# One expert's last turn moved between the halves of a down step, the first gather done by one-hot products, and the final norm done tile by tile

## The chip, the cores and the metric

The kernel runs on one core of a Trainium2 chip. The metric is device microseconds (us) from the start to the end of one execution. The engines are named as in the profile: PE (matrix products and transposes) with PEld (its weight loads), DVE (vector), ACT (scalar), POOL (GpSimd), and SP, which here only starts transfers. Queues that issue transfers are written SPq, ACTq and POOLq.

## The reference

The network is a two-layer trunk over 256 tokens of width 1024 in float32. Each layer has a token mixer, a cross-attention over 256 memory tokens and a channel mixer: a dense SwiGLU in layer 0, and in layer 1 eight experts, of which each token takes two. A final RMS norm ends it. The part that the change touches is this:

```python
def moe_swiglu(h, w_router, w_gu, w_down):
    logits = (t @ w_router).astype(jnp.float32)
    top_vals, top_idx = lax.top_k(logits, TOP_K)
    top_w = jax.nn.softmax(top_vals, axis=-1)
    ...
    for e in range(N_EXPERTS):
        out = out + gates[:, e:e + 1] * swiglu(t, w_gu[e], w_down[e])
...
    return rms_norm(x, final_norm_g)
```

Here `t` is 256x1024, `w_gu[e]` is 1024x7168 and `w_down[e]` is 3584x1024, so one expert has 44 MB of weights.

## The kernel before

**Splitting.** Every float32 weight goes through the chip as two float32r parts: ACT copies a piece of 128x2048 into `w_hi` (`split_hi`, L340), DVE takes `raw - w_hi` into `w_lo` (`split_lo`, L345), and PE forms hi*hi, hi*lo and lo*hi. SP streams the pieces of 1 MB into seven `raw` buffers; there are three `w_hi` and three `w_lo` buffers. So `hi` of piece q waits until PE has used piece q-3, `lo` follows `hi`, and PE follows `lo`.

**One expert** takes 42 pieces, twelve products of 512 columns each: for each of seven chunks c, four pieces of gate and up (`gate_up`, L1530 to L1532), then SiLU on ACT (`sil`, L783) and the product on DVE (`prod`, L1201), then four transposes on PE (`turn`, L1541) and the split of the result on ACT and DVE (`a_hi` L791, `a_lo` L1206), then two pieces of down (`down`, L1555 to L1557), called its halves below. `down(c-1)` stands behind `gate_up(c, 1)`. At the end of an expert stand `down(5)`, `turn(6)`, `gather` (eight transposes of the next expert's 128 token rows, L1507) and `down(6)`. Two banks hold the expert's output; ACT copies them to `y_rows` (L807) and stores them (L810) once all 42 pieces are used. Each expert works on 128 slots; the loop runs eight times.

**Routing.** Router products (L1487 to L1489), top two on DVE, ranks by five small products (L1497 to L1501), then the row numbers on DVE. POOL scatters the tokens `xn` with four indirect transfers into `x_sorted` in DRAM (L480). For the first expert ACT waits for the scatters and loads the first 128 rows into `x_rows` (L768), PE transposes them (`gather(0)`), and ACT and DVE split them into `xe_hi` and `xe_lo` (L763, L1180). For the other experts SP loads `x_rows` in the middle of the one before (L363).

**End.** When the last `y_rows` is stored (L813), POOL gathers for each tile of 128 tokens two sets of rows from `y_sorted` into `back` (L485), DVE adds them to `res` with their gate weights (L1231), and the norm of both tiles follows: squares on ACT (L522) and DVE (L840), the sum (L852), one root on ACT (L525), one reciprocal (L854), four scalings (L862), two stores (L394).

The order of each engine is written out by hand; the engines meet only in counted semaphores.

## Time and profile before

| what | value |
|---|---|
| median of three runs | 1655.53 us (1655.24 to 1656.52) |
| the profiled execution: its own time | 1653.4 us |
| its span, first to last instruction | 1651.6 us |
| busy: PE, DVE, ACT, POOL | 93%, 76%, 61%, 4% |
| experts, 656.7 to 1624.7 us | PE busy 955.4 of 968.0 us |
| from the router's splits to the first expert, 630.0 to 656.7 us | PE busy 9.0 of 26.7 us |
| from the last product to the end, 1624.7 to 1651.6 us | PE busy 0.0 of 26.9 us |

A busy PE is not PE at its peak, since the modelled end of a product (0.39 us) reaches into the next ones; the distance from start to start is the cost of one. In the rows below a timeline row has the start in us, the time of the group in us, engine, line, operation, output<-input, sizes, count, and in brackets the idle time of the engine before it with what ended that. In a row of stretches each engine has its busy time and, in parentheses, its instructions; PEclk is the granted clock as a share of 2.4 GHz.

### The profile page before, as it was taken

What the parts mean: (1) busy time and instruction counts of PE and PEld (TensorE: products, weight loads), DVE (VectorE), ACT (ScalarE), POOL (GpSimd) and SP (SyncE); (2) the same over time, 40 slices, a digit from 0 to 9 for tenths busy, and PEclk for the clock granted to TensorE, in tenths of its full rate; (3) what the DMA queues carried; (4) which work ended last, traced back from release to release, by engine and by line L of the source; (5) the groups of instructions that cost most, each with busy time, mean ns of one, the idle gap of its engine ahead of it and who ended that gap; (6) DMA issues with size and microseconds to landing.
All of it is one profiled execution on the core that took longest, in us unless ns stands there. A gap on an engine that the chain in (4) does not pass through costs nothing.

```text
span 1651.6 us, 21235 instructions
## 1 busy us (share of the span) xinstructions
PE 1530.1 (93%) x7993; PEld 1311.3 (79%) x7993; DVE 1255.1 (76%) x1005; ACT 1007.3 (61%) x858; POOL 68.2 (4%) x88
## 2 busy tenths in 40 slices
PE   6897889999898884999999999999999999999993
PEld 6895869999897773888887887887887887887882
DVE  5987554445669554888888888888888888888886
ACT  5344443433454533777777777777777777777773
POOL 3200004000020001000000000000000000000001
PEclk9998999999999897999999999999999999999997
DMA  9653339955443324899999999999999999999993
GB/s 348 207 179 118 124 119 332 318 200 179 153 154 102 117 100 153 307 368 373 374 389 351 377 390 347 390 377 359 380 384 352 394 374 352 393 371 360 390 372 114
DMA packets 211505, 476.52 MB, mean 289 GB/s; under 512 B 8098, under 2 KB 32851, under 8 KB 211457
## 3 DMA queue, kind: packets, MB, share of 16 engines
q1 hardware_dynamic: 203568, 448.82, 75.5%
q0 software_dynamic: 6304, 21.26, 3.9%
q10 hardware_dynamic: 1584, 5.77, 1.0%
q8 instruction: 33, 0.54, 0.1%
q14 instruction: 16, 0.12, 0.0%
HBM read 455.37 MB, written 20.45 MB: 288 GB/s over the span
## 4 chain that ended last, share of the span: by engine, by line
issue 60%; PE 31%; DVE 5%; ACT 1%; DMA 1%; POOL 0%; POOLq 0%; SPq 0%; DVEq 0%; ACTq 0%
PE bank L1272 6%; PE bank L1273 6%; PE bank L1274 5%; DVE z L942 1%; PE bank L1284 1%; PE bank L1286 1%; PE bank L1285 1%; DVE w_lo L345 1%; PE bank L1469 1%; PE bank L1468 1%; PE bank L1253 1%; PE bank L1470 1%; PE bank L1367 1%; PE bank L1432 1%; PE bank L1446 1%
## 5 line engine op out<-in xcount | busy, mean ns | idle before, releaser
L345 DVE TENSOR_TENSOR w_lo<-raw,w_hi 128x2048 fp32r<-128x2048 f32 (+1 forms) x422 | 960.8, 2288 | 290.2 <-ACT w_hi L340 290.1
L340 ACT ACTIVATE w_hi<-raw 128x2048 fp32r<-128x2048 f32 (+1 forms) x422 | 806.7, 1914 | 315.2 <-PE bank L1532 112.7
L1530 PE MATMUL bank<-w_hi,xe_hi 128*128 128x512 f32 x896 | 355.6, 397 | 5.4 <-DVE w_lo L345 4.8
L1532 PE MATMUL bank<-w_hi,xe_lo 128*128 128x512 f32 x896 | 350.5, 391 | 0.0
L1531 PE MATMUL bank<-w_lo,xe_hi 128*128 128x512 f32 x896 | 350.0, 391 | 0.0
L1272 PE MATMUL bank<-act_hi,w_hi 128*128 128x256 f32 x816 | 234.8, 288 | 8.2 <-issue 4.2
L1273 PE MATMUL bank<-act_lo,w_hi 128*128 128x256 f32 x816 | 233.4, 286 | 0.0
L1274 PE MATMUL bank<-act_hi,w_lo 128*128 128x256 f32 x816 | 233.1, 286 | 0.0
L1530 PEld LDWEIGHTS bank<-w_hi,xe_hi 128*128 128x128 f32 x896 | 169.0, 189 | 42.3 <-DVE w_lo L345 7.8
L1532 PEld LDWEIGHTS bank<-w_hi,xe_lo 128*128 128x128 f32 x896 | 168.9, 188 | 36.2
L1531 PEld LDWEIGHTS bank<-w_lo,xe_hi 128*128 128x128 f32 x896 | 169.1, 189 | 33.8
L1555 PE MATMUL bank<-w_hi,a_hi 128*128 128x512 f32 x448 | 175.2, 391 | 7.8 <-DVE a_lo L1206 7.8
L1557 PE MATMUL bank<-w_hi,a_lo 128*128 128x512 f32 x448 | 174.4, 389 | 0.0
L1556 PE MATMUL bank<-w_lo,a_hi 128*128 128x512 f32 x448 | 174.3, 389 | 0.0
L1272 PEld LDWEIGHTS bank<-act_hi,w_hi 128*128 128x128 f32 x816 | 159.2, 195 | 10.1 <-DVE act_lo L872 4.8
L1273 PEld LDWEIGHTS bank<-act_lo,w_hi 128*128 128x128 f32 x816 | 159.3, 195 | 0.4
L1274 PEld LDWEIGHTS bank<-act_hi,w_lo 128*128 128x128 f32 x816 | 159.1, 195 | 0.0
L1555 PEld LDWEIGHTS bank<-w_hi,a_hi 128*128 128x128 f32 x448 | 84.1, 188 | 26.9 <-DVE w_lo L345 9.7
L1557 PEld LDWEIGHTS bank<-w_hi,a_lo 128*128 128x128 f32 x448 | 84.1, 188 | 17.5
L1556 PEld LDWEIGHTS bank<-w_lo,a_hi 128*128 128x128 f32 x448 | 84.1, 188 | 17.2
L942 DVE SCALAR_TENSOR_TENSOR z<-hpad,par,z 128x256 f32<-128x256 f32 x138 | 66.6, 545 | 0.4
L783 ACT ACTIVATE sil<-bank 128x512 f32<-128x512 f32 x56 | 33.5, 599 | 39.8 <-PE bank L1532 39.8
(232 smaller groups left out, 1221.6 us busy)
## 6 DMA issues: line engine op xcount, KB each, us to landing
raw<-in_w_gu_moe_dram SPq DMA_DIRECT2D x227, 1024.0 KB, 7.4
raw<-in_w_down_moe_dram SPq DMA_DIRECT2D x112, 1024.0 KB, 7.2
raw<-in_w_gu_dense_dram SPq DMA_DIRECT2D x22, 1024.0 KB, 5.1
raw<-in_w_in_dram SPq DMA_DIRECT2D x16, 1024.0 KB, 8.4
raw<-in_w_down_dense_dram SPq DMA_DIRECT2D x11, 1024.0 KB, 5.1
x_sorted<-zeros POOLq DMA_DIRECT2D x17, 512.0 KB, 12.8
raw<-in_w_mem_kv_dram SPq DMA_DIRECT2D x8, 1024.0 KB, 6.7
raw<-in_w_out_dram SPq DMA_DIRECT2D x8, 1024.0 KB, 4.8
```

The lines of the kernel that those rows point to most:

```text
L340: nc.scalar.activation(w_hi[q % SPLIT][:, 0:n], raw[q % RAW][:, 0:n], ACT.Copy).then_inc(hi_done, 1)
L345: nc.vector.tensor_tensor(w_lo[q % SPLIT][:, 0:n], raw[q % RAW][:, 0:n], w_hi[q % SPLIT][:, 0:n].bitcast(F32), ALU.subtract).then_inc(lo_d ...
L942: ins = nc.vector.scalar_tensor_tensor(out=acc, in0=src, scalar=w, in1=acc, op0=ALU.mult, op1=ALU.add)
L1272: mm(dst, hi[:, k, cols], act_hi[:, k0 + k, :], start=begin, stop=False, skip_group_check=True)
L1273: mm(dst, hi[:, k, cols], act_lo[:, k0 + k, :], start=False, stop=False, skip_group_check=True)
L1274: ins = mm(dst, lo[:, k, cols], act_hi[:, k0 + k, :], start=False, stop=end, skip_group_check=True)
L1530: mm(dst, xe_hi[:, kk, :], hi[:, k, :], start=kk == 0, stop=False)
L1531: mm(dst, xe_hi[:, kk, :], lo[:, k, :], start=False, stop=False)
L1532: ins = mm(dst, xe_lo[:, kk, :], hi[:, k, :], start=False, stop=kk == KD - 1)
L1555: mm(bank[4 + o][:, :], ah, hi[:, k, w], start=begin, stop=False)
L1556: mm(bank[4 + o][:, :], ah, lo[:, k, w], start=False, stop=False)
L1557: ins = mm(bank[4 + o][:, :], al, hi[:, k, w], start=False, stop=end)
```

## The change

Three edits and what goes with them.

1. In every expert `turn(6)` now stands between the two halves of `down(5)`. ACT and DVE take their part of the split (`a_hi`, `a_lo`) ahead of the last weight piece of the expert.
2. ACT splits the third piece of the next expert before it copies out `y_rows`, not after the store.
3. The first expert's tokens come from `xn` in SBUF. ACT and DVE split `xn` into `tok_hi` and `tok_lo` (128x2048 each), DVE makes a one-hot matrix `pick` from the ranks, and PE forms 32 products of 128 columns in place of the eight transposes. The load of `x_rows` by ACT is gone, and the wait for the scatters moves to SP's first load of `x_rows`. The constant table grows by 128 columns.
4. At the end DVE waits for each gathered set of rows alone, the second set is added in halves of 512 columns, ACT squares three of the four halves, and the root, the reciprocal and the scaling are done for one tile and then for the other.

The buffer of zeros moves into a part of `stat`: POOL sets it later, and ACT waits for the transfers that read it before it uses `stat` in layer 1.

```diff
@@ sync: load_rows
+                sp.wait_ge(x_scattered, 16 * 2 * NT)
                 sp.wait_ge(gathered, it * 2 + 2)
@@ scalar
             hi_upto(MOE0 + AHEAD_E - 1)
+            nc.scalar.activation(tok_hi[:, :, :], xn[:, :, :], ACT.Copy).then_inc(tok_split, 1)
             preload(ACT.Exp)
...
-            act.wait_ge(x_scattered, 16 * 2 * NT)
-            act.dma_start(x_rows[:, :], x_sorted[0:SLOTS, :]).then_inc(x_in, 16)
...
-                    hi(6 * CE - 4, 6 * CE)
+                    hi(6 * CE - 4, 6 * CE - 1)
                     a_split(CE - 1)
+                    hi(6 * CE - 1, 6 * CE)
                     gather_hi(it + 1)
-                    hi(NE_PIECE, NE_PIECE + AHEAD_E - 1)
+                    hi(NE_PIECE, NE_PIECE + AHEAD_E)
                     act.wait_ge(used, before + (MOE0 + NE_PIECE))
...
                     act.dma_start(y_sorted[bass.ds(it * SLOTS, SLOTS), :], y_rows[:, :]).then_inc(y_stored, 16)
-                    hi(NE_PIECE + AHEAD_E - 1, NE_PIECE + AHEAD_E)
...
+            def last_root(t):
+                act.wait_ge(last_ss, t + 1)
+                nc.scalar.activation(sd[:, t:t + 1], ss[:, t:t + 1], ACT.Sqrt, scale=1.0 / D,
+                                     bias=eps_col).then_inc(last_sd, 1)
+            for t, c in ((0, 0), (0, 1), (1, 0)):
+                act.wait_ge(added[t], c + 1)
+                nc.scalar.activation(xn[:, t, cols], res[:, t, cols], ACT.Square,
+                                     accum_out=part[:, t, c:c + 1]).then_inc(last_sq, 1)
@@ vector
+            dve.wait_ge(tok_split, 1)
+            nc.vector.tensor_tensor(tok_lo[:, :, :], xn[:, :, :], tok_hi[:, :, :].bitcast(F32),
+                                    ALU.subtract).then_inc(tok_split, 1)
             dve.wait_ge(ranks, 1)
+            for t in range(NT):
+                ins = nc.vector.tensor_scalar(pick[:, t, :], iota, slot0[:, t, :], None, ALU.is_equal)
+            ins.then_inc(picked, 1)
...
-                    lo(6 * CE - 2, 6 * CE)
+                    lo(6 * CE - 2, 6 * CE - 1)
                     a_split(CE - 1)
+                    lo(6 * CE - 1, 6 * CE)
@@ tensor
-            gather(0)
+            for k in range(KD):
+                for t in range(NT):
+                    mm(dst, tok_hi[:, t, cols], pick[:, t, :], start=t == 0, stop=False)
+                    ins = mm(dst, tok_lo[:, t, cols], pick[:, t, :], start=False, stop=t == NT - 1)
...
                         gate_up(c, 1)
-                        down(c - 1)
+                        if c < CE - 1:
+                            down(c - 1)
+                    down(CE - 2, (0,))
                     turn(CE - 1)
+                    down(CE - 2, (1,))
                     gather(it + 1)
                     down(CE - 1)
```

PE's row at the end of an expert, before: the last products of `down(5)` (on `a_hi`, `a_lo`), the turn (`prod`), the gather (`x_rows`), and the first products of `down(6)`.

```order
3795 L1555 MATMUL bank<-w_hi,a_hi 128x512
3796 L1556 MATMUL bank<-w_lo,a_hi 128x512
3797 L1557 MATMUL bank<-w_hi,a_lo 128x512
3798 L1537 REGISTER_ALU
3799 L1541 MATMUL bank<-cst,prod 128x128 x4
3800 L1505 ISA
3801 L1507 MATMUL bank<-cst,x_rows 128x128 x8
3802 L1259 REGISTER_ALU
3803 L1555 MATMUL bank<-w_hi,a_hi 128x512
```

The same place on PE in the changed kernel, from the end of the first half of `down(5)`.

```order
3815 L1610 MATMUL bank<-w_hi,a_lo 128x512
3816 L1590 REGISTER_ALU
3817 L1594 MATMUL bank<-cst,prod 128x128 x4
3818 L1303 REGISTER_ALU
3819 L1608 MATMUL bank<-w_hi,a_hi 128x512
...
3830 L1610 MATMUL bank<-w_hi,a_lo 128x512
3831 L1549 ISA
3832 L1551 MATMUL bank<-cst,x_rows 128x128 x8
3833 L1303 REGISTER_ALU
```

The turn now has the twelve products of the second half and the eight transposes behind it, where it had the eight transposes alone.

ACT's row at the end of an expert, before; `w_hi1<-raw5` is the expert's last piece, and the three `w_hi` rows from `raw6` on are the next expert's first three.

```order
400 L340 ACTIVATE w_hi1<-raw5 128x2048
401 L786 REGISTER_ALU
402 L791 ACTIVATE a_hi0<-bank6 128x512
404 L763 ACTIVATE xe_hi<-bank2 128x512
406 L763 ACTIVATE xe_hi<-bank3 128x512
408 L340 ACTIVATE w_hi2<-raw6 128x2048
411 L340 ACTIVATE w_hi0<-raw0 128x2048
414 L807 ACTIVATE y_rows<-bank4 128x512
415 L807 ACTIVATE y_rows<-bank5 128x512
418 L810 DMA y_sorted<-y_rows 128x1024
419 L340 ACTIVATE w_hi1<-raw1 128x2048
```

And in the changed kernel:

```order
400 L798 ACTIVATE a_hi0<-bank6 128x512
402 L348 ACTIVATE w_hi1<-raw5 128x2048
404 L772 ACTIVATE xe_hi<-bank2 128x512
406 L772 ACTIVATE xe_hi<-bank3 128x512
408 L348 ACTIVATE w_hi2<-raw6 128x2048
411 L348 ACTIVATE w_hi0<-raw0 128x2048
413 L348 ACTIVATE w_hi1<-raw1 128x2048
415 L815 ACTIVATE y_rows<-bank4 128x512
416 L815 ACTIVATE y_rows<-bank5 128x512
419 L818 DMA y_sorted<-y_rows 128x1024
```

`a_hi` has passed the expert's last weight piece, and the next expert's third piece has passed the copy and the store of `y_rows`.

DVE's row in the routing, changed kernel: four instructions (`tok_lo` to `pick`, five counted singly) stand ahead of the row numbers, where before `hot_rank` followed the first row.

```order
247 L1175 TENSOR_SCALAR row<-idx 128x4
248 L1178 TENSOR_TENSOR tok_lo<-xn,tok_hi 128x2048
249 L1184 SCALAR_TENSOR_TENSOR slot<-bank,mask 128x2
250 L1186 TENSOR_SCALAR slot<-slot 128x2
251 L1188 TENSOR_SCALAR pick<-cst,slot 128x128 x2
252 L1191 TENSOR_TENSOR hot_rank<-bank,hot 128x32
```

All that DVE computed there for the scatters stands five instructions later.

## Rows read from the trace of the kernel before

**Rows 1.** Waits of PE, 656 to 1626 us: total, times, longest.

```profile
PE bank L1555 <- DVE a_lo L1206: 7.8, 8, 1.0
PE bank L1530 <- DVE w_lo L345: 4.8, 7, 0.7
```

**Rows 2.** Timeline, end of the first expert, PE, DVE and ACT.

```profile
765.92 0.39 PE L1555 MATMUL bank<-w_hi,a_hi 128*128 128x512 f32 x1
...
767.57 0.68 DVE L1201 TENSOR_TENSOR prod<-bank,sil 128x512 f32<-128x512 f32 x1
...
771.37 0.60 PE L1541 MATMUL bank<-cst,prod 128*128 128x128 f32 x4
...
771.80 1.04 PE L1507 MATMUL bank<-cst,x_rows 128*128 128x128 f32 x8
772.00 0.60 ACT L791 ACTIVATE a_hi<-bank 128x512 fp32r<-128x512 f32 x1 [1.24 <-PE bank L1541]
...
773.01 0.68 DVE L1206 TENSOR_TENSOR a_lo<-bank,a_hi 128x512 fp32r<-128x512 f32 x1
...
773.82 0.49 PE L1555 MATMUL bank<-w_hi,a_hi 128*128 128x512 f32 x1 [0.98 <-DVE a_lo L1206]
```

**Rows 3.** Timeline, start of the second expert, ACT and PE.

```profile
779.68 1.09 ACT L807 ACTIVATE y_rows<-bank 128x512 f32<-128x512 f32 x2 [0.88 <-PE bank L1557]
...
781.43 3.72 ACT L340 ACTIVATE w_hi<-raw 128x2048 fp32r<-128x2048 f32 x2 [0.66 <-ACT y_rows L807]
...
784.62 0.39 PE L1532 MATMUL bank<-w_hi,xe_lo 128*128 128x512 f32 x1
785.73 0.50 PE L1530 MATMUL bank<-w_hi,xe_hi 128*128 128x512 f32 x1 [0.72 <-DVE w_lo L345]
```

**Rows 4.** Timeline, routing to the first expert's first product.

```profile
633.27 1.91 ACT L340 ACTIVATE w_hi<-raw 128x2048 fp32r<-128x2048 f32 x1
...
635.22 2.29 DVE L345 TENSOR_TENSOR w_lo<-raw,w_hi 128x2048 fp32r<-128x2048 f32 x1 [1.01 <-ACT w_hi L340]
...
639.51 0.16 DVE L1155 TENSOR_SCALAR row<-idx 128x4 f32<-128x4 f32 x1
...
640.97 0.19 DVE L1159 TENSOR_TENSOR hot_rank<-bank,hot 128x32 f32<-128x32 f32 x1 [1.29 <-PE bank L1501]
...
654.08 1.97 PE L1507 MATMUL bank<-cst,x_rows 128*128 128x128 f32 x8 [13.15 <-DMA x_rows<-x_sorted]
...
656.70 0.79 PE L1530 MATMUL bank<-w_hi,xe_hi 128*128 128x512 f32 x1 [0.65 <-DVE xe_lo L1180]
```

**Rows 5.** Stretches: length, busy PE, PEld, DVE, ACT, POOL, PEclk, DMA share, GB/s.

```profile
628.60:631.90 3.30, 2.60 (x12) 2.60 (x13) 3.23 (x5) 1.20 (x2) 0.37 (x1) 0.51 0.11 42
632.00:636.00 4.00, 2.23 (x20) 1.65 (x19) 2.83 (x5) 3.83 (x5) 0.07 (x1) 0.99 0.44 135
...
642.20:662.60 20.40, 7.87 (x22) 6.21 (x23) 2.11 (x8) 1.58 (x3) 3.97 (x4) 0.50 0.34 129
...
777.00:897.80 120.80, 119.09 (x542) 98.23 (x541) 104.68 (x59) 89.38 (x61) 0.00 (x0) 1.00 1.01 372
820.00:830.00 10.00, 10.00 (x46) 8.29 (x45) 8.80 (x6) 7.37 (x4) 0.00 (x0) 1.00 1.04 396
```

**Rows 6.** Chain of waits: start us, us, what (attention scores, float32, 256 columns).

```profile
583.60 7.16 PE bank L1432 x32
```

**Rows 7.** Timeline, the end: POOL's gathers and DVE.

```profile
1629.21 2.42 POOL L485 DMA_INDIRECT back<-y_sorted,row  x1 [981.59 <-ACT small L813]
...
1634.45 0.94 POOL L485 DMA_INDIRECT back<-y_sorted,row  x1 [0.30 <-issue]
1637.47 5.21 DVE L1231 SCALAR_TENSOR_TENSOR res<-back,gw,res 128x1024 f32<-128x1024 f32 x4 [6.70 <-DMA back<-y_sorted,row]
...
1644.78 2.74 DVE L862 SCALAR_TENSOR_TENSOR xn<-res,small,gain 128x512 f32<-128x512 f32 x4
```

**Rows 8.** Transfers by line: size, median us from issue to landing.

```profile
back<-y_sorted,row POOLq DMA_INDIRECT x4, 5.6
```

More of the change, by code:

```diff
@@ L50 @@
 X_AT = 16
[L53 removed]
+C_ID, C_ONE, C_TRI, C_IOTA, C_INV = 0, 128, 256, 384, 512
 C_IOTA8 = C_INV + 2 * S
@@ L168, in trunk @@
         stat = sb("stat", [P, 8, S], scope=dense)
+        zeros = stat[:, 7, 0:P]
         mixer = dense.enter_context(ExitStack())
@@ L183, in trunk @@
         y_rows = sb("y_rows", [P, D], scope=moe)
+        first = moe.enter_context(ExitStack())
+        tok_hi = sb("tok_hi", [P, NT, D], F32R, scope=first)
+        tok_lo = sb("tok_lo", [P, NT, D], F32R, scope=first)
+        first.close()
         back = sb("back", [P, 2, NT, D], scope=moe)
@@ L466, in _ @@
                     load_gain(4)
+                    nc.gpsimd.memset(zeros, 0.0).then_inc(zeros_set, 1)
                     pool.wait_ge(zeros_set, 1)
@@ L1228, in _ @@
             for t in range(NT):
-                dve.wait_ge(y_back[t], 16 * 2)
-                for j in range(2):
-                    ins = nc.vector.scalar_tensor_tensor(out=res[:, t, :], in0=back[:, j, t, :], scalar=gw[:, j, t, :],
-                                                         in1=res[:, t, :], op0=ALU.mult, op1=ALU.add)
-                    if j == 0:
-                        link(ins)
-                ins.then_inc(added, 1)
-            dve.wait_ge(added, NT)
-            for c in range(2):
-                last = square(res, c)
-            dve.wait_ge(chain, last)
-            norm(7)
+                dve.wait_ge(y_back[t][0], 16)
+                link(nc.vector.scalar_tensor_tensor(out=res[:, t, :], in0=back[:, 0, t, :], scalar=gw[:, 0, t, :],
+                                                    in1=res[:, t, :], op0=ALU.mult, op1=ALU.add))
+                dve.wait_ge(y_back[t][1], 16)
+                for c in range(2):
+                    cols = slice(c * 512, (c + 1) * 512)
+                    nc.vector.scalar_tensor_tensor(out=res[:, t, cols], in0=back[:, 1, t, cols], scalar=gw[:, 1, t, :],
+                                                   in1=res[:, t, cols], op0=ALU.mult, op1=ALU.add).then_inc(added[t], 1)
+            dve.wait_ge(added[1], 2)
+            last = square(res, 1)
+            dve.wait_ge(s_gain, 16 * 7)
+            for t in range(NT):
+                dve.wait_ge(last_sq, 2 + t)
+                if t:
+                    dve.wait_ge(chain, last)
+                nc.vector.tensor_tensor(ss[:, t:t + 1], part[:, t, 0:1], part[:, t, 1:2], ALU.add).then_inc(last_ss, 1)
+            for t in range(NT):
+                dve.wait_ge(last_sd, t + 1)
+                link(nc.vector.reciprocal(rstd[:, t:t + 1], sd[:, t:t + 1]))
+                for c in range(2):
+                    cols = slice(c * 512, (c + 1) * 512)
+                    nc.vector.scalar_tensor_tensor(out=xn[:, t, cols], in0=res[:, t, cols], scalar=rstd[:, t:t + 1],
+                                                   in1=gain[:, cols], op0=ALU.mult, op1=ALU.mult).then_inc(last_x, 1)
         @block.tensor
@@ L1510, in gather @@
                         ins.then_inc(gathered, 1)
-            gather(0)
+            pe.wait_ge(tok_split, 2)
+            pe.wait_ge(picked, 1)
+            for k in range(KD):
+                dst = pair[1][k // 4][:, (k % 4) * SLOTS:(k % 4 + 1) * SLOTS]
+                for t in range(NT):
+                    cols = slice(k * P, (k + 1) * P)
+                    mm(dst, tok_hi[:, t, cols], pick[:, t, :], start=t == 0, stop=False)
+                    ins = mm(dst, tok_lo[:, t, cols], pick[:, t, :], start=False, stop=t == NT - 1)
+                if k % 4 == 3:
+                    ins.then_inc(gathered, 1)
             pe.wait_ge(routed, 1)
@@ L1543, in turn, with down @@
                         ins.then_inc(m_tr, 1)
-                    def down(c):
+                    def down(c, halves=(0, 1)):
                         pe.wait_ge(m_alo, it * CE + (c + 1))
-                        for half in range(2):
+                        for half in halves:
                             hi, lo = take(MOE0 + (6 * c + 8 if c < CE - 1 else 6 * CE - 2) + half, 2, it)
```

36 lines of the change are left out of this document (22 added, 14 removed).

## The prediction

> **What bounds the kernel now.** I read first the busy shares and the stretches, then PE's waits, then the timeline at the places that the change touches. In the stretch of one expert PE is busy 119.09 of 120.80 us at full clock, DVE 104.68 and ACT 89.38 [rows 5]: PE's own row is the bound, and only its gaps can be won. The list of waits shows two, once per expert: 8 before the last down step, for DVE's `a_lo`, and 7 before the next expert's third piece, for its `w_lo` [rows 1]. The rest is outside the experts: PE stands still from the routing to the first expert, and the tail after the last product is a chain of transfers and vector work. So there are four terms.
>
> **Term 1, the turn (8 times).** Before, PE makes the last turn at 771.37, the eight transposes of the next gather from 771.80, and then waits for ACT's and DVE's split: `a_hi` at 772.00, `a_lo` from 773.01 to 773.69, `down(6)` at 773.82 [rows 2]. Four transposes took 0.43 us from start to start, so eight take 0.86 and PE could have gone on at 772.66: the wait costs 1.16 us. (The 0.98 in the brackets counts the modelled end of the last transpose.) In the changed row twelve products stand between turn and gather. The 24 products of `down(5)` took 765.92 to 771.37, 0.227 each, so half a down step is 2.72 us. PE reaches the turn at 768.64 on the old clock of events, has it done by 769.1, the second half by 771.8, the gather by 772.7. ACT can start `a_hi` 0.63 after the turn's start as before (771.37 to 772.00), at 769.3, since its split of piece 40 starts when PE has used piece 37 (765.92 plus 0.2) and lasts 1.91 [rows 4]. DVE's `w_lo` of that piece follows `prod` (ends 768.25) and lasts 2.29 [rows 4], to 770.5; `a_lo` ends at 771.2. That is 1.5 us before PE wants it. What is late next: the expert's last piece (41) now stands behind `a_hi` and `a_lo`: `hi` 769.8 to 771.7, `lo` to 774.0, wanted at 772.7 + 2.72 = 775.4. Covered by 1.4. The gather's own splits come behind that, 5.4 us ahead of their use. The tightest spot is the turn itself: `prod` ends at 768.25 and PE arrives at 768.64, 0.39 us, of which the hand-over took 0.13 elsewhere (773.69 to 773.82). So the wait goes whole: 8 x 1.16 = **9.3 us saved**. Bounds: 0 if the turn waits as long for `prod` as PE waited for the split before, and 9.3.
>
> **Term 2, the next expert's third piece (7 times).** Before, ACT is free when the last product ends, copies `y_rows` at 779.68 (1.09 us), starts the store, and only then splits the third piece from 781.43; DVE ends its `lo` some 4.2 us after that, and PE, whose product before starts at 784.62, resumes at 785.73 and not at 784.85 [rows 3]: 0.88 us. With the split first it starts at about 779.6, 1.8 us earlier, so the wait goes. Late next is the fourth piece: behind the copy (to 782.6) and the store (0.66 to the next split) its `hi` runs 783.2 to 785.1 and `lo` to 787.4 on the same clock, and PE wants it at 784.85 + 2.72 = 787.57. This holds by 0.1 to 0.2 us. I count 7 x 0.88 = **6.2 saved**, between 0 (the wait moves one piece on) and 6.2. `y_rows` is stored 1.9 us later; nothing waits for it but the next expert's copy, a whole expert later, and at the end.
>
> **Term 3, the first gather.** Added on ACT: `tok_hi`, 2048 columns as a `w_hi`, 1.91, from 635.2 to 637.1; the table load and the exponential behind it are not waited for by PE. Added on DVE: `tok_lo`, 2048 columns as a `w_lo`, 2.29, which starts after the row at 639.51 and ends at 641.9, when the ranks are in (DVE used them at 640.97) [rows 4]; then two small instructions and two of 128 columns, about 0.2 each: `pick` at 642.8, PE at 642.9. Gone: the scatters, their landing and the load of `x_rows`, until 654.08 [rows 4]. The scatters themselves start 1.8 us later; SP's wait for them stands ahead of the load of `x_rows` and of the raw loads behind it, sixteen pieces into the stream, so it is never felt.
>
> Then 32 products of 128 columns. The trace has no float32r product that short. Low bound: the 128x128 transposes, 0.43 us for four, 0.108 each at full clock, twice that at half [rows 2]. High bound: float32's rate. A float32 product is two instructions, 0.224 each for 256 columns at full clock [rows 6], so 0.224 for one of 128 columns, 0.448 at half clock. The clock: it was low from 642.2 to 662.6 [rows 5], though PE worked from 654.08, and it came back in under 2.7 us of work before 632 [rows 5]. I take 6 us of work, so until 648.9. Low: 28 products by 648.9, the other 4 by 649.4. High: 13 by then, the others by 653.1. With the 0.65 us to the first expert product as before (656.05 to 656.70), the experts start at 650.0 or at 653.7, at full clock. Before they started at 656.70 and ran 5.9 us at half clock, which is as good as 659.65 at full clock. The gain is 9.6 or 5.9. One row has the shape and the other has the missing rate, and I take the middle: **7.8 saved**. Outer bounds: 11 (clock back in 2.7 us, cheap products) and 1.7 (dear products, all at half clock, 14.3 us).
>
> Here a rule speaks for a larger gain. The transposes that ended before 632 brought the clock back alone: 0.51 while they ran, 0.99 after [rows 5]. The Trainium skill, TensorE: Matmul & The Clock Gate, Part 4: PE-mode transpose, says that transposes do not count as PE work for the clock in the same way; the trace disagrees, and the measurement decides. By the rule, real products in place of transposes would start the clock's return from their own start; by the trace both do, so the sum gets nothing for it.
>
> **Term 4, the two ends.** The last expert also splits the useless third piece first, so its `y_rows` and all behind it come one `w_hi` later: **1.9 lost**. In the final norm the sets land 5.6 us after their issue [rows 8], at 1634.8 (issue 1629.21), 1637.4, 1638.8 and 1640.0 [rows 7]. DVE's first add (5.21 / 4 = 1.3 us) now hides ahead of 1637.47; the adds end at 1641.5 and not at 1642.68, and no gather is waited for longer than 0.1 us. Before, 2.1 us pass to the first scaling (two squares, sum, root, reciprocal); with one square left to DVE (a half tile is 2.74 / 4 = 0.69) it is 1.5, plus one more reciprocal of 0.2 between the tiles. The last scaling ends at 1646.0 instead of 1647.5: **1.5 saved**. At the start the constants grow by 64 KB, at 372 GB/s under 0.2 us, and only if the first transposes wait for them: **0.1 lost**. The zeros are set on POOL ahead of transfers whose end ACT needs only in layer 1: nothing.
>
> **Sum.** -9.3 - 6.2 - 7.8 + 1.9 - 1.5 + 0.1 = -22.8 us. The profiled execution took 1653.4 (span 1651.6), so it would be 1630.6; the median of the runs shown is 2.1 above it, and against 1655.5 I forecast **1632.7 us**.
>
> **Rivals.**
> - Dear and cold one-hot products. All 32 at float32's rate and half clock end at 657.2, the experts start at 657.9: term 3 is 1.7, the time 1638.8. For it: no short float32r row, and the clock took 8.5 us of work once [rows 4, 5]. Against: here the work is unbroken. Chance 0.12.
> - The wait of term 2 moves to the fourth piece (its cover is 0.1 us): 6.2 less, 1638.9. Chance 0.09.
> - The weight stream is the bound. DMA's share is 1.01 and 372 GB/s over an expert [rows 5]; if that could not rise, terms 1 and 2 would be nothing: 1648.2. Against: an expert without gaps needs 372 x 120.8 / 118.7 = 379, and one stretch moves 396 [rows 5]; ACT never waited for a raw buffer. Chance 0.05. The Trainium skill, DMA: Bandwidth & Descriptors, Where 436 GB/s comes from, lets a limit of about 358 GB/s per core bind for transfers from HBM, by which the stream would bind already and this rival would win; the trace's 372 and 396 disagree.
> - Slower. The turn overtakes `prod`. DVE works in order, and `prod` stands behind two `w_lo` of 2.29; PE, which no longer pauses, comes round earlier. If something on DVE puts `prod` off, every expert pays what exceeds 0.39 us. The change is a loss from 22.8 / 8 = 2.9 us of wait, `prod` 3.3 us late, for instance one `w_lo` and one `xe_lo` pair more ahead of it (3.5): the turn then costs 3.1 x 8 = 25, and the time is 1657.5. Against: those `w_lo` follow `hi`s that PE itself releases. Chance 0.04.
>
> **How the numbers follow.** Forecast 0.70, rivals 0.12, 0.09, 0.05 and 0.04. The forecast's own range is 1629 to 1636, from term 3's bounds and the runs' spread. The first two rivals end at 1639, and the range of 1627 to 1640 leaves out about 0.15. Some 3.3 us (0.2%) is what a measurement of this kernel can tell from no change. Faster: the first three cases and most of the stream's, 0.95; same 0.01; slower 0.04.
>
> **What would show it.** Right: PE's wait for `a_lo` before the last down step is gone, the turn's start follows `prod` by over 0.13, experts repeat every 118.7 us and not 120.7; the wait at the next expert's third piece is gone and none stands at the fourth; the first expert product comes at 650 to 654 with the clock at full; the last `y_rows` copy starts behind a `w_hi`, and the last scaling ends 16.8 us after POOL's first gather starts (before, 18.3). Wrong: a new wait of PE for `prod` or for the fourth piece's `w_lo`, ACT waiting for raw transfers, or one-hot products 0.4 us apart throughout.

## The result and the profile after

The changed kernel takes 1631.96 us (median of 4 runs, 1631.05 to 1632.26), the kernel before beside it 1655.38 (4 runs, 1653.37 to 1656.52): ratio 0.9859, 95% interval 0.9842 to 0.9876. Forecast was 1632.7, range 1627 to 1640. The profiled execution took 1631.95, its span is 1630.2.

The total fits better than its parts do. To see the parts, both spans are cut at six landmarks that both timelines show. The first `w_hi` of the experts stands ahead of all that was changed except for the table and the zeros.

| stretch, us | before | after | difference |
|---|---|---|---|
| start to the experts' first `w_hi` | 633.27 | 635.87 | +2.60 |
| that `w_hi` to the first expert product | 23.43 | 16.38 | -7.05 |
| first to last expert product | 967.63 | 952.79 | -14.84 |
| last product to the copy to `y_rows` | 0.51 | 2.24 | +1.73 |
| that copy to POOL's first gather | 4.37 | 4.37 | 0.00 |
| POOL's first gather to the end of the last scaling | 18.31 | 15.43 | -2.88 |
| last scaling to the end | 4.06 | 3.06 | -0.99 |
| span | 1651.6 | 1630.2 | -21.4 |

The first row cannot be read from one execution. The four kernels that keep the old table and zeros (before and three of those below) read 633.15 to 634.49 there, mean 633.8; the ten with the longer table and the moved zeros read 633.95 to 636.17, mean 635.1. So about half of the 2.60 is spread of executions, and some 1.3 us may be the price of the table and the zeros, where the sum had 0.1: the first transposes start at 11.99 to 12.28 us with them and at 11.45 to 11.81 without. No run changes them alone. Behind the first row the gain is 24.0 us, where the sum had 22.8.

**The experts.** PE's waits between 656 and 1606 us (total, times, longest), the answer to [rows 1]:

```profile
PE bank L1583 <- DVE w_lo L353: 0.9, 5, 0.2
```

The wait for `a_lo` is gone, and so is that for the third piece; a small one is new. Here is the end of the first expert after (start, length, engine), to be read beside [rows 2]:

```profile
761.57 0.68 DVE L1233 TENSOR_TENSOR prod<-bank,sil 128x512 f32<-128x512 f32 x1
...
762.66 0.60 PE L1594 MATMUL bank<-cst,prod 128*128 128x128 f32 x4
...
763.29 0.60 ACT L798 ACTIVATE a_hi<-bank 128x512 fp32r<-128x512 f32 x1 [1.24 <-PE bank L1594]
763.78 1.91 ACT L348 ACTIVATE w_hi<-raw 128x2048 fp32r<-128x2048 f32 x1
...
764.37 0.68 DVE L1238 TENSOR_TENSOR a_lo<-bank,a_hi 128x512 fp32r<-128x512 f32 x1
...
765.73 2.29 DVE L353 TENSOR_TENSOR w_lo<-raw,w_hi 128x2048 fp32r<-128x2048 f32 x1 [0.67 <-ACT w_hi L348]
...
765.85 1.03 PE L1551 MATMUL bank<-cst,x_rows 128*128 128x128 f32 x8
...
766.64 0.48 PE L1608 MATMUL bank<-w_hi,a_hi 128*128 128x512 f32 x1
```

`prod` ends at 762.25 and the turn starts at 762.66 without a wait: 0.41 us clear, where 0.39 was worked out. `a_lo` is done at 765.05, 1.6 us before `down(6)` wants it. From the gather's start to `down(6)` now pass 0.79 us, before 2.02 (771.80 to 773.82): 1.23 us less in each expert.

The start of the second expert, beside [rows 3]:

```profile
772.38 1.92 ACT L348 ACTIVATE w_hi<-raw 128x2048 fp32r<-128x2048 f32 x1 [0.79 <-PE bank L1610]
774.21 1.06 ACT L815 ACTIVATE y_rows<-bank 128x512 f32<-128x512 f32 x2
775.44 0.38 ACTq L818 DMA_DIRECT2D y_sorted<-y_rows  x1
776.44 1.92 ACT L348 ACTIVATE w_hi<-raw 128x2048 fp32r<-128x2048 f32 x1 [1.17 <-issue]
...
778.39 4.58 DVE L353 TENSOR_TENSOR w_lo<-raw,w_hi 128x2048 fp32r<-128x2048 f32 x2 [1.76 <-ACT w_hi L348]
...
780.12 0.39 PE L1585 MATMUL bank<-w_hi,xe_lo 128*128 128x512 f32 x1
780.73 0.50 PE L1583 MATMUL bank<-w_hi,xe_hi 128*128 128x512 f32 x1 [0.23 <-DVE w_lo L353]
```

The third piece is split first, as meant. But the fourth piece's `w_hi` starts 1.17 us after the copy, not 0.66 as the third piece's did before. PE's products stand 0.61 us apart there and not 0.23: 0.38 us of wait (the bracket counts from the modelled end of the product, hence 0.23). So experts repeat every 119.00 us (before 120.73), and not every 118.7.

**The first gather.** After, beside [rows 4]:

```profile
635.87 1.91 ACT L348 ACTIVATE w_hi<-raw 128x2048 fp32r<-128x2048 f32 x1
637.67 1.91 ACT L762 ACTIVATE tok_hi<-xn 128x2048 fp32r<-128x2048 f32 x1
...
642.17 2.28 DVE L1178 TENSOR_TENSOR tok_lo<-xn,tok_hi 128x2048 fp32r<-128x2048 f32 x1
...
644.76 0.48 DVE L1188 TENSOR_SCALAR pick<-cst,slot 128x128 fp32r<-128x128 f32 x2
...
645.39 0.45 PE L1562 MATMUL bank<-pick,tok_hi 128*128 128x128 f32 x1 [1.87 <-DVE pick L1188]
645.64 0.42 PE L1563 MATMUL bank<-pick,tok_lo 128*128 128x128 f32 x1
...
652.04 0.41 PE L1563 MATMUL bank<-pick,tok_lo 128*128 128x128 f32 x1
652.25 0.73 PE L1583 MATMUL bank<-w_hi,xe_hi 128*128 128x512 f32 x1
...
654.49 0.63 PE L1585 MATMUL bank<-w_hi,xe_lo 128*128 128x512 f32 x1
654.92 0.51 PE L1583 MATMUL bank<-w_hi,xe_hi 128*128 128x512 f32 x1
655.26 0.39 PE L1584 MATMUL bank<-w_lo,xe_hi 128*128 128x512 f32 x1
```

The stretches (length, busy PE, PEld, DVE, ACT, POOL, PEclk, DMA share, GB/s) beside [rows 5]:

```profile
644.90:655.10 10.20, 9.71 (x39) 9.16 (x40) 3.42 (x17) 1.19 (x2) 3.96 (x4) 0.50 0.52 206
657.00:660.00 3.00, 3.00 (x15) 2.49 (x14) 1.45 (x1) 2.20 (x3) 0.00 (x0) 1.00 0.00 0
...
770.00:889.00 119.00, 118.77 (x542) 98.04 (x541) 104.69 (x59) 89.14 (x61) 0.00 (x0) 1.00 1.03 378
810.00:820.00 10.00, 10.00 (x46) 8.29 (x45) 9.23 (x6) 6.94 (x4) 0.00 (x0) 1.00 1.04 398
```

The 32 one-hot products stand 0.213 us apart throughout, at half clock. The clock stayed at half (1.2 GHz) until 655.1, and the first six expert products ran at it too. An expert fills 118.77 of its 119.00 us with PE, and the stream moves 378 GB/s, 398 in one stretch.

**The end.** After, POOL and DVE, beside [rows 7]:

```profile
1607.41 2.29 DVE L353 TENSOR_TENSOR w_lo<-raw,w_hi 128x2048 fp32r<-128x2048 f32 x1 [0.42 <-ACT w_hi L348]
1611.65 0.99 POOL L494 DMA_INDIRECT back<-y_sorted,row  x1 [959.86 <-ACT small L820]
...
1615.85 1.28 DVE L1263 SCALAR_TENSOR_TENSOR res<-back,gw,res 128x1024 f32<-128x1024 f32 x1 [6.15 <-DMA back<-y_sorted,row]
...
1625.67 1.41 DVE L1283 SCALAR_TENSOR_TENSOR xn<-res,small,gain 128x512 f32<-128x512 f32 x2
```

POOL's first gather lasts 0.99 us, where it lasted 2.42 before. Nobody edited it.

### The profile page after: what moved, and what is told of

Same layout as the page of the kernel before. It is cut to its first block, busy times and chain, and to the rows that moved or that the text cites. A ratio compares the mean times of both kernels' runs of the same rounds, so it can differ in the third digit from the quotient of the medians.

```text
span 1630.2 us, 21289 instructions
## 1 busy us (share of the span) xinstructions
PE 1534.0 (94%) x8017; PEld 1317.4 (81%) x8017; DVE 1258.2 (77%) x1012; ACT 1009.1 (62%) x862; POOL 66.8 (4%) x88
## 4 chain that ended last, share of the span: by engine, by line
issue 60%; PE 32%; DVE 5%; ACT 1%; DMA 1%; POOL 0%; POOLq 0%; SPq 0%; DVEq 0%; ACTq 0%
PE bank L1316 6%; PE bank L1317 6%; PE bank L1318 6%; DVE z L962 1%; PE bank L1328 1%; PE bank L1330 1%; PE bank L1329 1%; DVE w_lo L353 1%; PE bank L1513 1%; PE bank L1512 1%; PE bank L1297 1%; PE bank L1514 1%; PE bank L1411 1%; PE bank L1476 1%; PE bank L1490 1%
```

## Experiments

Ratios are to the kernel before, run beside each; its median was 1653.62 for the first four, 1654.06 for the next four, 1654.67 for three and 1654.49 for the last. "Behind" is the span without its first stretch, the start to the first `w_hi`: 1018.3 before, 994.3 after. As the kernel before took 1653.6 to 1655.4 in the different rounds, medians are compared below by how far each lies under the kernel before of its own round: 23.4 us for the changed kernel.

| kernel | median, us | ratio (95%) | behind | period | POOL's first gather |
|---|---|---|---|---|---|
| turn alone | 1644.45 | 0.9941 (0.9924 to 0.9957) | 1008.8 | 119.55 | 2.43 |
| third piece alone | 1650.72 | 0.9979 (0.9970 to 0.9989) | 1013.2 | 120.2 | 0.98 |
| first gather alone | 1645.49 | 0.9951 (0.9934 to 0.9967) | 1009.3 | 120.73 | 2.41 |
| end alone | 1651.52 | 0.9987 (0.9977 to 0.9996) | 1015.6 | 120.73 | 2.42 |
| after, store by POOL | 1627.88 | 0.9843 (0.9826 to 0.9859) | 991.9 | 118.51 | 1.00 |
| after, PE kept busy | 1625.50 | 0.9835 (0.9819 to 0.9852) | 989.3 | 119.0 | 0.99 |
| after, turn ahead of both halves | 1660.90 | 1.0043 (1.0027 to 1.0059) | 1023.0 | 123.0 | 0.99 |
| after, vector work beside the gather | 1631.88 (one run) | | 995.8 | 119.0 | 2.92 |
| after, both improvements | 1622.47 | 0.9805 (0.9788 to 0.9821) | 986.7 | 118.51 | 1.00 |
| after, third piece put back | 1633.34 | 0.9877 (0.9860 to 0.9893) | 997.1 | 119.49 | 2.41 |
| after, filler before the gather only | 1626.57 | 0.9831 (0.9815 to 0.9847) | 989.7 | 119.0 | 0.99 |
| after, short work behind the store | 1631.02 | 0.9854 (0.9838 to 0.9871) | 994.2 | 119.0 | 0.99 |

### The four parts, each alone

**The turn alone** (the kernel before, with ACT's, DVE's and PE's part of it):

```diff
-                        down(c - 1)
+                        if c < CE - 1:
+                            down(c - 1)
+                    down(CE - 2, (0,))
                     turn(CE - 1)
+                    down(CE - 2, (1,))
```

> Only the turn between the halves of down(5), with the matching order on ACT and DVE. Theory: the wait for a_lo goes whole in each expert and nothing takes its place: 8 x 1.23 = 9.8 us less, about 1645.5, experts 119.5 us apart where they were 120.7, PE's wait at the next expert's third piece still 0.7 as shown in the idle list. Rival: half of what the changed kernel won per expert came from the other edit and the turn alone gives 8 x 0.6 = 5 us, about 1650.5, with a wait for prod or for the last piece's w_lo in the list.

The median is 9.2 us below that of before. PE's waits between 656 and 1616 us are two, the old one at the third piece and one that any first expert has:

```profile
PE bank L1532 <- DVE w_lo L345: 4.8, 7, 0.7
PE bank L1532 <- DVE xe_lo L1181: 0.6, 1, 0.6
```

The wait for `a_lo` is gone from all eight experts, and nothing took its place: 1.18 us an expert.

**The third piece alone:**

```diff
-                    hi(NE_PIECE, NE_PIECE + AHEAD_E - 1)
+                    hi(NE_PIECE, NE_PIECE + AHEAD_E)
                     act.wait_ge(used, before + (MOE0 + NE_PIECE))
...
-                    hi(NE_PIECE + AHEAD_E - 1, NE_PIECE + AHEAD_E)
```

> Only ACT's split of the next expert's third piece ahead of the copy of y_rows. Theory: the wait moves to the fourth piece and shrinks from 0.88 to 0.38 us, 7 x 0.5 = 3.5 us, and the end comes 1.9 us later: 1.6 us less in all, about 1653.8, experts 120.2 us apart, a wait of about 0.2 in the idle list at the first product after 48 of the expert's... that is at the fourth piece. Rival (the term as I predicted it): the wait goes, 6.2 - 1.9 = 4.3 us less, about 1651.1, experts 119.8 apart.

The median falls by 2.9 us only. Experts repeat every 120.2 us and not 120.73: 7 x 0.53 = 3.7 saved. The last `y_rows` comes 1.73 later (2.24 us after the last product, not 0.51), and POOL's first gather is 1.44 shorter: -3.7 + 1.7 - 1.4 = -3.4, near the median's 2.9. The span behind the first `w_hi` shows 5.1 less, and the rest of that is the clock. It came back at 659.2 here (0.58 over the first of these stretches) and not at 662.8:

```profile
655.00:660.00 5.00, 4.35 (x14) 3.25 (x13) 1.38 (x2) 1.07 (x2) 0.00 (x0) 0.58 0.00 2
660.00:662.00 2.00, 2.00 (x10) 1.63 (x10) 0.00 (x0) 1.28 (x1) 0.00 (x0) 1.00 0.00 0
```

In this one execution the clock was back 5.5 us after the gather's start (653.73), in that of before 8.7 us after it (654.08 to 662.8), although both run the same code there; in the turn alone and the end alone it took 8.8.

**The first gather alone** (the one-hot products of the change in the kernel before, with the table and the zeros):

```diff
-            gather(0)
+            pe.wait_ge(tok_split, 2)
+            pe.wait_ge(picked, 1)
+            for k in range(KD):
...
+                    mm(dst, tok_hi[:, t, cols], pick[:, t, :], start=t == 0, stop=False)
+                    ins = mm(dst, tok_lo[:, t, cols], pick[:, t, :], start=False, stop=t == NT - 1)
```

> Only the first expert's tokens by one-hot products, with the longer constant table and the moved zeros. Theory A: from the split of the first expert piece on 8.6 us are won, and the 2.6 us by which the changed kernel's profiled execution came later to that point are the spread of executions: about 1646.8, and w_hi of that first piece at either time. Theory B: those 2.6 us belong to this edit (table, order of the memsets, places in SBUF): about 1649.4, with that w_hi at 635.9 and not at 633.3. Either: one-hot products 0.213 us apart throughout, first expert product about 16.4 us after that w_hi starts (23.4 before).

The median falls by 8.1 us. The first expert product comes 16.39 us after the first `w_hi`, as in the kernel after.

**The end alone** (the adds, the norm and the stores by tiles):

```diff
-            norm(7, last_adds=True)
+            for t, c in ((0, 0), (0, 1), (1, 0)):
...
+            for t in range(NT):
+                last_root(t)
```

> Only the end by tiles. Theory: 1.5 us less, about 1653.9; from POOL's first gather to the end of the last scaling 16.8 us if that gather takes 2.42 us to issue as before. If the 1.4 us more that the changed kernel won there come from this edit, the first gather issues in 1.0 us and the time is about 1652.5; if they come from elsewhere (code ahead of it on POOL) it still takes 2.42.

The median falls by 2.1 us. From POOL's first gather to the last scaling's end pass 16.61 us (before 18.31), from there to the end 3.08 (before 4.06). The four alone sum to 9.2 + 2.9 + 8.1 + 2.1 = 22.3 us; the whole gave 23.4. In the traces, behind the first `w_hi`, they sum to 26.3, the whole to 24.0: the shorter last stretch (1.0) stands in two of the four, and the earlier clock of the third piece's execution (some 1.8) is none of its edit.

### What the third piece lost

**The store given to POOL.** ACT no longer waits for its own copy to end and no longer starts the store; POOL does, in a loop of its own.

```diff
 (POOL)
+            with pool.Fori(0, n_pass) as ps:
+                with pool.Fori(0, E) as e:
+                    it = ps * E + e
+                    pool.wait_ge(y_out, it * 2 + 4)
+                    pool.dma_start(y_sorted[bass.ds(it * SLOTS, SLOTS), :], y_rows[:, :]).then_inc(y_stored, 16)
 (ACT)
-                    act.wait_ge(y_out, it * 2 + 4)
-                    act.dma_start(y_sorted[bass.ds(it * SLOTS, SLOTS), :], y_rows[:, :]).then_inc(y_stored, 16)
```

> The changed kernel with the store of y_rows started by POOL in a loop of its own instead of ACT; ACT copies the two banks and goes straight on to the next expert's fourth piece. Theory: the 0.38 us that PE still loses at the fourth piece of seven experts is the 1.17 us that ACT stands between the copy and that piece's w_hi; without it experts are 118.6 us apart and not 119.0, 2.7 us less, about 1629.5, if the store at the end is not slower. Rival: the store on POOL is held by DVE's w_lo and comes 1 to 2 us later at the end, which eats it: about 1631.

The timeline of ACT at the second expert:

```profile
774.53 1.06 ACT L823 ACTIVATE y_rows<-bank 128x512 f32<-128x512 f32 x2
775.48 1.92 ACT L348 ACTIVATE w_hi<-raw 128x2048 fp32r<-128x2048 f32 x1
```

The fourth piece follows the copy at once, the list of waits names none for PE in the experts, and they repeat every 118.51 us: 3.5 us in seven. POOL starts the store 0.74 us later than ACT did, once on the path at the end. That leaves some 2.7; behind the first `w_hi` the trace shows 2.4, and the medians 2.8 (26.2 us below the kernel before, where the changed kernel was 23.4).

**Short work behind the store.** What are the 0.5 us between the store's issue and the next `w_hi`? Before, that `w_hi` stood in the same round of ACT's loop; after, the loop's end lies between. A copy of 512 columns, whose result is not used, was put last in the loop's body.

```diff
                     act.dma_start(y_sorted[bass.ds(it * SLOTS, SLOTS), :], y_rows[:, :]).then_inc(y_stored, 16)
+                    nc.scalar.activation(sil[1][:, :], res[:, 0, 0:512], ACT.Copy)
```

> The changed kernel with one instruction more on ACT per expert, behind the store of y_rows and thus the last of the loop's body: a copy of 512 columns into a buffer that is free (0.6 us, result unused). In the changed kernel 0.62 us pass between the issue of that store (775.44, 0.38 long) and the next piece's w_hi (776.44), where before the change 0.10 passed (780.95, 0.38, then 781.43); before, that w_hi stood in the same round of the loop, now it stands behind the loop's end. Theory A (ACT's queue passes the loop's end in these 0.5 us, which any running instruction covers): the copy starts about 0.1 after the issue, w_hi follows it without a gap at the same place as in the changed kernel or within 0.1 us, experts repeat every 119.0 to 119.1 us. Theory B (each instruction behind such an issue comes 0.6 us late, wherever the loop ends): the copy starts 0.6 after the issue and w_hi comes 0.5 to 0.6 later than in the changed kernel, PE's wait at the fourth piece grows by as much and experts repeat every 119.5 to 119.6 us.

The timeline of ACT:

```profile
773.83 1.06 ACT L815 ACTIVATE y_rows<-bank 128x512 f32<-128x512 f32 x2
775.07 0.38 ACTq L818 DMA_DIRECT2D y_sorted<-y_rows  x1
775.49 0.63 ACT L819 ACTIVATE sil<-res 128x512 f32<-128x512 f32 x1 [0.60 <-ACT y_rows L815]
776.10 1.92 ACT L348 ACTIVATE w_hi<-raw 128x2048 fp32r<-128x2048 f32 x1
```

The added copy starts 0.04 us after the issue, and `w_hi` follows it without a gap, 1.21 us after the end of `y_rows` (1.17 in the kernel after). The added 0.63 us cost 0.04. So the queue does not come late behind an issue in general: the half microsecond belongs to the loop's end, and a running instruction covers it. The records of ACT's own queue show the steps. In the changed kernel the issue ends at 775.82; the loop's counter follows at 775.85, its compare and branch at 775.91 (both on the loop's line), the next round's register work at 776.18 and 776.35, and `w_hi` at 776.44. With the short work the same steps stand from 775.51 to 776.05, beside the running copy. Theory A holds.

**The third piece put back:**

```diff
-                    hi(NE_PIECE, NE_PIECE + AHEAD_E)
+                    hi(NE_PIECE, NE_PIECE + AHEAD_E - 1)
...
                     act.dma_start(y_sorted[bass.ds(it * SLOTS, SLOTS), :], y_rows[:, :]).then_inc(y_stored, 16)
+                    hi(NE_PIECE + AHEAD_E - 1, NE_PIECE + AHEAD_E)
```

> The changed kernel with only the next expert's third piece put back behind the store of y_rows. Theory A (the move was worth 0.5 us in each of seven experts because the wait went to the fourth piece, it cost 1.73 us on the last y_rows, and it took 1.43 us off POOL's first gather, which now again runs beside DVE's split of that piece): slower than the changed kernel by 3.5 - 1.73 + 1.43 = 3.2 us, experts repeat every 119.5 us, POOL's first gather lasts 2.4 us. Theory B (the predicted size of 0.88 per expert and no effect on POOL): slower by 6.2 - 1.9 = 4.3 us, experts every 119.6 to 119.9, POOL's first gather 0.99.

Experts repeat every 119.49 us, POOL's first gather lasts 2.41, and the span behind the first `w_hi` is 2.8 us longer than in the changed kernel. Theory A had 3.2 and theory B 4.3, with experts at 119.6 or more and POOL at 0.99. By the ratios, 0.9877 and 0.9859, it is 3.0 us and by the medians 2.1, but the intervals overlap; the period and POOL's row decide.

### Whom POOL's first gather waits for

In all kernels that split the last expert's useless third piece behind the store, POOL's first gather lasts 2.4 us; in all others but the next it lasts 0.99. Before, DVE's `w_lo` of that piece runs beside it (to 1630.76; POOL from 1629.21 [rows 7]):

```profile
1628.47 2.29 DVE L345 TENSOR_TENSOR w_lo<-raw,w_hi 128x2048 fp32r<-128x2048 f32 x1 [2.19 <-ACT w_hi L340]
```

In the next kernel DVE does one instruction of the same kind and shape beside the gather, and its result is not used:

```diff
+            dve.wait_ge(y_all, 1)
+            nc.vector.tensor_tensor(act_lo[:, :, :], act_hi[:, :, :].bitcast(F32), act_hi[:, :, :].bitcast(F32), ALU.subtract)
             for t in range(NT):
                 dve.wait_ge(y_back[t][0], 16)
```

> The changed kernel with one useless DVE instruction of 128x2048 on two SBUF operands (2.3 us, result unread) that starts when the last store has landed, so that it runs beside POOL's first gather, as the dummy third piece's w_lo did before. Theory: it holds the gather on POOL: 2.4 us to issue and not 0.99, and everything behind it 1.4 us later, span about 1631.6 against 1630.2. Rival: the long first issue before had another cause (first use of that code): 0.99 us again and no change.

The timeline of DVE and POOL with it:

```profile
1609.77 2.29 DVE L1262 TENSOR_TENSOR act_lo<-act_hi 128x2048 fp32r<-128x2048 f32 x1 [1.72 <-ACT small L820]
...
1610.00 2.92 POOL L494 DMA_INDIRECT back<-y_sorted,row  x1 [959.76 <-ACT small L820]
```

and in the kernel with the third piece put back:

```profile
1611.27 2.29 DVE L353 TENSOR_TENSOR w_lo<-raw,w_hi 128x2048 fp32r<-128x2048 f32 x1 [2.20 <-ACT w_hi L348]
...
1612.02 2.41 POOL L494 DMA_INDIRECT back<-y_sorted,row  x1 [961.54 <-ACT small L821]
```

The gather ends 0.87 us after DVE's instruction before, 0.87 here (1614.43 less 1613.56) and 0.86 in the one above (1612.92 less 1612.06), and it lasts 0.99 with no such neighbour. With the added vector instruction the last scaling ends 1.6 us later after POOL's start than without. (This is one run. POOL started 0.23 us after the vector instruction, and not 0.74 as before, hence 2.92 us and not the 2.4 expected.) So nearly its whole work stands still until DVE is done: it is not slowed in proportion. The Trainium skill, GPSIMD Engine Reference, 1. Specifications, says that GpSimd's way to SBUF is shared with VectorE and contended by vector instructions with two inputs in SBUF, and SBUF — State Buffer, Terms, that the shared ports are held for a full instruction while the loser blocks. By that rule the gather's work starts when `w_lo` is done; the trace agrees, with 0.86 to 0.87 us from there in all six kernels that have such a neighbour.

### The first gather and the clock

**PE kept busy.** Eight products of 512 columns into a free bank stand ahead of the one-hot products and six ahead of the ranks; their results are not used.

```diff
+            pe.wait_ge(lo_done, MOE0 + 1)
+            for _ in range(6):
+                mm(bank[7][:, :], act_hi[:, 0, 0:P], w_hi[MOE0 % SPLIT][:, 0:512], start=True, stop=True)
             pe.wait_ge(masks, 1)
...
+            for _ in range(8):
+                mm(bank[7][:, :], act_hi[:, 0, 0:P], w_hi[MOE0 % SPLIT][:, 0:512], start=True, stop=True)
             pe.wait_ge(tok_split, 2)
```

> The changed kernel with 6 products of 512 columns that nobody reads between the router's transposes and the ranks, and 8 more between the ranks and the one-hot products, so that PE does not pause while DVE makes tok_lo and pick. Theory A: the clock fell because PE paused; now it stays high, the one-hot products are 0.108 us apart and not 0.213, the first expert product comes 13 us after w_hi of the first piece and not 16.4, and no low clock follows: 4.8 us less, about 1627.2. Theory B: the one-hot products themselves do not hold the clock (they run 6.9 us and it does not come back): it falls during them or behind them, and 1 to 3 us are won, 1629 to 1631. If the products are 0.213 apart at full clock, that is the dear price of the prediction after all.

The clock stays at full (2.4 GHz), the one-hot products stand 0.111 us apart, and the first expert product comes 13.13 us after the first `w_hi`, not 16.38. Behind the first `w_hi` the span is 5.0 us shorter. By the medians it lies 28.6 us under its kernel before, 5.1 more than the changed kernel does; by the ratios it is 4.0 more.

**Filler before the gather only.** The same with the eight alone:

> The changed kernel with eight filler products between the ranks and the one-hot products, none between the router's products and the ranks. Theory A (the pause of PE before the one-hot products is the one that lets the clock fall): the clock stays at full, the first expert product comes as early as with all fourteen (13.1 us after the first w_hi of the experts), time about 1625.5. Theory B (the clock has fallen already in the pause ahead of the ranks): the filler runs at half clock and takes 0.43 us a product, the clock comes back during or after the one-hot products, and the first expert product comes 14 to 17 us after the first w_hi; time 1627 to 1633.

The stretch that answers to 644.90 to 655.10 of the kernel after (its PEclk is 1.00, not 0.50):

```profile
643.20:653.40 10.20, 10.20 (x62) 8.86 (x62) 4.91 (x20) 2.79 (x4) 3.97 (x4) 1.00 0.58 232
```

and PE's timeline at its start:

```profile
643.24 2.08 PE L1557 MATMUL bank<-w_hi,act_hi 128*128 128x512 f32 x8
645.26 0.30 PE L1564 MATMUL bank<-pick,tok_hi 128*128 128x128 f32 x1
```

The first expert product comes at +13.12, as with all fourteen. So filling the pause of 1.87 us between the ranks and the one-hot products is enough to keep the clock, and the pause ahead of the ranks (1.47 us) does not lose it. In the changed kernel too the clock is still at full until 644.9. Theory A holds.

### The slower rival's mechanism

**The turn ahead of both halves.** Here PE reaches the turn half a down step, 2.7 us, earlier than in the change.

```diff
-                    down(CE - 2, (0,))
                     turn(CE - 1)
-                    down(CE - 2, (1,))
+                    down(CE - 2)
```

> The changed kernel with turn(6) ahead of both halves of down(5), right behind gate_up(6, 1). Theory (the mechanism of my slower rival): PE reaches the turn 2.3 us before DVE has prod, waits 2.4 us in every expert, and nothing gives it back: experts 121.4 us apart, 8 x 2.4 = 19 us more, about 1651. Rival: DVE, which then stands behind less, has prod earlier and the wait is under 1 us: under 1640.

Slower than before, by 0.43%. PE's waits between 656 and 1634 us:

```profile
PE bank L1594 <- DVE prod L1233: 17.8, 8, 2.2
PE bank L1583 <- DVE w_lo L353: 1.2, 7, 0.2
```

The turn waits up to 2.2 us for `prod` in each expert. Two of the seven periods are 121.4 to 121.5, the other five 123.0. The difference is the clock, which fell once behind the pause in six of the eight experts. One such stretch:

```profile
1498.20:1501.20 3.00, 3.00 (x9) 2.35 (x8) 1.77 (x2) 0.32 (x1) 0.00 (x0) 0.50 0.99 347
```

Its products are 0.43 us apart and not 0.23. So 121.45 - 119.0 = 2.4 us an expert is the wait, and 1.6 more in five of them is the clock. The price of a turn that comes too early was real; between the halves it is cleared by 0.41 us.

### Both improvements at once

POOL's store and all fourteen filler products, in the kernel after:

> The changed kernel with both improvements at once: POOL starts the stores of y_rows, and fourteen filler products keep PE busy between the router's products and the one-hot products. If the two gains lie in different stretches and simply add (theory A): POOL's store gave 4.1 us and the filler products 6.5 us by the medians (by landmarks of the traces 0.5 per expert, 3.4, and 4.7 in all for the gather and the experts), so the time is 1631.96 - 2.7 - 4.8 = 1624.5 by the theory's own terms and 1621.4 by the two medians, experts repeat every 118.5 us. If one gives up what the other gained, for instance because an earlier first expert meets weights that are not yet there (theory B): about 1626 to 1628.

1622.47 us, between theory A's two numbers and 32.2 us below before. The lower of the two numbers took 4.1 and 6.5 us from medians of different rounds; with 2.8 and 5.1 the sum is 23.4 + 2.8 + 5.1 = 31.3 us below before. Experts repeat every 118.51 us, the first expert product comes at +13.12, and the span behind the first `w_hi` is 7.7 us shorter than after; the two alone have 2.4 and 5.0. They add, and theory A holds. It is the fastest of all kernels run, 7.7 us below the changed kernel by the traces and 8.8 by the medians.

## Why the prediction was right, and where not

1. **Term 1, the turn: right in mechanism and size.** 9.3 predicted; 1.18 to 1.23 us an expert, 9.4 to 9.8 in all, and 9.2 by the medians of the turn alone. The places foreseen for `prod`, the turn, `a_lo` and the last piece hold to 0.2 us: the turn starts 0.41 after `prod`'s end (0.39 predicted), and the last piece's `w_lo` ends at 768.02, 1.3 us before its use at 769.36 (766.64 plus 2.72), where 1.4 was worked out.
2. **Term 2, the third piece: the step that failed.** 7 x 0.88 = 6.2 predicted, 7 x 0.5 = 3.5 to 3.7 measured. The failing number is the time from the copy's end to the next split, taken as 0.66 from a row where the split stood in the same round of the loop. Moved, it stands behind the loop's end: 1.17. These 0.51 us ate the cover, which was given as 0.1 to 0.2, and left 0.38 us of wait. The short work behind the store shows that it is the loop's end. The rival "the wait moves to the fourth piece" was right on the place, but only 0.38 of 0.88 moved there; neither case had the size.
3. **Term 3, the first gather: the sum was near by two errors that met.** 7.8 predicted, 8.6 by the traces (7.05 up to the first expert product, and the 1.5 that is left of 14.84 when the seven periods, 12.1, and the eighth turn, 1.2, are taken off: the clock in the first expert), 8.1 by the medians of it alone, in which the shorter last stretch and the later start are mixed. `pick` and the first one-hot product came where they were put (645.39 less the 2.60 of the later start is 642.79, against 642.9). The products cost the cheap bound, 0.213 at half clock; the middle taken between the bounds gave away 1.8. The clock came back after 9.7 us of work (645.39 to 655.1) and not 6, which cost 1.9 more. The 0.65 us of gap ahead of the first expert product did not come: it starts 0.21 after the last one-hot product. So the 7.8 was near by luck, not by its steps. The first expert product stands at 652.25, between the 650 and 654 of the forecast, but only by the later start: less the 2.60 it is 649.65, ahead of the early bound, since the gap did not come. "With the clock at full" did not hold. One reading was loose: the transposes that the prediction ends before 632 run from 629.3 to 632.6, so the clock came back while they ran; what was concluded from them stands.
4. **Term 4, the ends: two rows as predicted, two missed.** The last `y_rows` came 1.73 later (1.9 predicted). POOL's first gather ran 1.43 shorter, which nobody had in the sum: with the third piece split earlier, DVE is idle when POOL starts. Without that the last scaling ends at 15.43 + 1.43 = 16.86 after POOL's first gather starts, predicted 16.8. And the stretch from the last scaling to the end is 0.99 shorter. It takes 3.06 to 3.09 us in every kernel that has the first gather's or the end's part of the change, and 4.06 in before and the two alone that have neither. The DMA records show where: the last store takes 3.6 us from issue to landing in those three and 2.6 to 2.7 in the others. In those three a transfer of 8 KB on queue q14, of the kind "instruction", runs from 2.05 to 2.36 us after the last scaling, in the middle of the store, and three of the store's packets start only at 2.36, 2.71 and 3.02. In the other eleven that transfer runs 1.5 to 3.2 us before the last scaling ends, and no packet of the store starts after 2.2. What moves the transfer was not tried, so that this 1.0 us belongs to the edits themselves is not shown.
5. **The sum.** Predicted -22.8, measured -24.0 behind the first `w_hi`, -23.4 by the medians. The shortfall of term 2 (2.7) was more than made up by POOL (1.4), the end's last stretch (1.0), term 3 (0.8) and the rest; a part of that may have gone again at the start, where the table had 0.1. POOL and the last stretch were in nobody's sum, so that the total came within 0.7 us of the forecast is in part luck.
6. **The rivals.** Dear, cold products: cold they were, dear not. The stream: 378 GB/s over an expert at a share of 1.03, with no wait for a raw buffer, and with POOL's store it went on to 118.51 us an expert, so it is not the bound. The slower rival's mechanism is real, as the turn ahead of both halves shows, but needed 2.3 us of earlier arrival beyond the 0.39 of cover.

## What to carry to other kernels

When work is moved past a wait of the bounding engine, work out the next deadline with the gaps of the new place, not with those of the old: a queue's loop end cost half a microsecond once no running instruction covered it, and the cover had been 0.1 to 0.2. Look for the short pause ahead of a burst of matrix products: eight products in it, 2.1 us of work for nothing, gave back some 5 us. And a transfer that POOL prepares belongs beside an idle DVE, since a vector instruction with two inputs in SBUF put nearly the whole of it off here.

## What was not expected of the hardware

- POOL's indirect gather, which takes 0.99 us alone, ends 0.86 to 0.87 us after a vector instruction of 128x2048 with two inputs that runs as it starts, whenever it started: it was 2.41 to 2.43 us long in five kernels and 2.92 in the sixth.
- An 8 KB transfer of the kind "instruction" that fell into the last store went with 1.0 us more to its landing, in three kernels of three, against none in eleven.
- Products in float32r of 128 columns stand 0.213 us apart at half clock and 0.111 at full, the price of the 128x128 transposes [rows 2], so the row with the right shape was the better guide than the row with the nearer number format.
- The clock's return is not a fixed price. It took 9.7 us of work after; in the four kernels that share the old code at this place it took 8.7 to 8.8 us from the gather's start in three and 5.5 in one. Filling a pause of 1.87 us ahead of the one-hot products kept the clock, and a pause of 2.2 in the middle of an expert lost it in six experts of eight.
